# Last expert quad and last norm: the former combine and the gate rows moved ahead of the gates, and the norm's squares and roots handled another way

**Profile.** The page is one execution under the profiler, slowest core; times in us unless marked ns, Lnnn a source line. Parts: engine busy times, 40 slices in busy tenths (PEclk is TensorE's granted clock), DMA queues, the critical chain, the costliest instruction groups (busy, mean ns, idle before and its releaser), DMA issues.

```text
span 1158.6 us, 13913 instructions
## 1 busy us (share of the span) xinstructions
PE 837.3 (72%) x5890; PEld 435.9 (38%) x5890; DVE 154.4 (13%) x418; ACT 152.3 (13%) x338; POOL 67.9 (6%) x86
## 2 busy tenths in 40 slices
PE   9999999575656474838699899855656464656497
PEld 8555684141313131303354576332312121221235
DVE  1142431000000000000014534100000000000002
ACT  2245131000000000000010344000000000000001
POOL 0010120000000000000001542000000000000000
PEclk9999999796869696969799999987778878787898
DMA  9942758999999999999999457999999999999993
GB/s 378 421 188 77 290 218 360 428 427 427 428 429 425 428 430 427 426 430 429 426 425 421 172 198 290 424 429 427 429 427 425 430 427 429 427 428 428 428 428 142
DMA packets 37089, 438.08 MB, mean 378 GB/s; under 512 B 4144, under 2 KB 5168, under 8 KB 10288
## 3 DMA queue, kind: packets, MB, share of 16 engines
q1 hardware_dynamic: 36464, 434.92, 89.6%
q10 hardware_dynamic: 576, 2.44, 0.5%
HBM read 436.30 MB, written 1.05 MB: 377 GB/s over the span
## 4 chain that ended last, share of the span: by engine, by line
PE 44%; DMA 43%; issue 6%; DVE 2%; SPq 2%; POOL 1%; ACT 1%; POOLq 0%; DVEq 0%; ACTq 0%
PE bank L1147 19%; DMA ring<-in_w_up 9%; PE bank L874 8%; DMA arena<-in_w_up 8%; DMA ring<-in_w_down 7%; DMA arena<-in_w_gate 7%; DMA ring<-in_w_gate 7%; DMA arena<-in_w_down 5%; PE bank L1020 4%; PE bank L910 2%; SPq L414 2%; PE bank L1288 1%; PE bank L853 1%; PE bank L1100 1%; PE bank L882 1%
## 5 line engine op out<-in xcount | busy, mean ns | idle before, releaser
L1147 PE MATMUL bank<-ring,hg 128*32 128x512 f32 x1792 | 291.7, 708 | 267.6 <-DMA arena<-in_w_gate 74.4
L1147 PEld LDWEIGHTS bank<-ring,hg 128*32 128x32 f32 x1792 | 77.0, 127 | 455.2 <-issue 364.3
L1147 PE MATMUL bank<-arena,hg 128*32 128x512 f32 x256 | 141.0, 714 | 0.0
L1147 PE MATMUL bank<-ring,arena 128*32 128x512 f32 x704 | 105.7, 630 | 29.6 <-DMA ring<-in_w_down 16.9
L874 PE MATMUL bank<-ring,hg 128*128 128x512 f32 x224 | 98.9, 595 | 0.0
L1648 DVE TENSOR_TENSOR arena<-arena,bank 128x512 f32<-128x512 f32 x16 | 11.0, 688 | 541.0 <-PE bank L1147 541.0
L1020 PE MATMUL bank<-arena,ring 128*128 128x256 f32 x256 | 64.1, 388 | 1.4 <-ACT arena L822 1.4
L1147 PEld LDWEIGHTS bank<-ring,arena 128*32 128x32 f32 x704 | 29.1, 115 | 88.7 <-issue 75.5
L1147 PE MATMUL bank<-arena 128*32 128x512 f32 x192 | 59.8, 613 | 1.4 <-ACT arena L733 1.4
L874 PEld LDWEIGHTS bank<-ring,hg 128*128 128x128 f32 x224 | 41.7, 190 | 49.0 <-issue 48.5
L1100 PEld LDWEIGHTS bank<-arena,hr 128*128 128x128 f32 x448 | 51.1, 192 | 11.7 <-issue 11.7
(11 more groups left out here) (206 smaller groups left out, 664.3 us busy)
## 6 DMA issues: line engine op xcount, KB each, us to landing
ring<-in_w_up SPq DMA_DIRECT2D x56, 2048.0 KB, 21.7
ring<-in_w_gate SPq DMA_DIRECT2D x50, 2048.0 KB, 20.1
ring<-in_w_down SPq DMA_DIRECT2D x48, 2048.0 KB, 20.3
arena<-in_w_down SPq DMA_DIRECT2D x8, 2048.0 KB, 10.1
arena<-in_w_up SPq DMA_DIRECT2D x8, 2048.0 KB, 29.3
arena<-in_w_gate SPq DMA_DIRECT2D x8, 2048.0 KB, 27.6
ring<-w_ab SPq DMA_DIRECT2D x6, 2048.0 KB, 30.9
arena<-in_w_down SPq DMA_DIRECT2D x12, 1024.0 KB, 27.0
```

What stands on the lines that cost most here:

```text
L1147: op = pe.matmul(dst[rows, :], lhsT[:, q, rows], unit[s][:, q, cols], start=(q == 0), stop=(q == steps - 1))
```

**Timings so far.**

| What | Value |
|---|---|
| Median of 3 runs | 1161.84 us |
| The profiled execution | 1160.42 us, span 1158.6 us |
| PE busy | 837.3 us (72%) |
| Bytes moved, mean rate | 438.08 MB, 378 GB/s (427 to 430 GB/s in the slices of the quads) |
| Layer 0, last quad: ups start | 574.15 us, for 12.07 us |
| Layer 0: four downs start at | 588.43, 592.59, 596.69, 601.40 us |
| Layer 0: fillers behind the first three combines | 1.09 us each |
| Layer 1's first projection (L1288) starts at | 605.09 us |
| Layer 1: hT copies of the last norm start, output multiplies start, end of span | 1144.54, 1152.55, 1158.6 us |

**Task.**

```python
def rms_norm(x, g):
    y = xf * lax.rsqrt(jnp.mean(jnp.square(xf), axis=-1, keepdims=True) + EPS)
    return (y * g.astype(jnp.float32)).astype(x.dtype)
...
def expert_block(args):          # D_MODEL 1024, D_EXPERT 512
    xb, e = args
    h = jax.nn.silu(xb @ w_gate[e]) * (xb @ w_up[e])
    return h @ w_down[e]
...
for layer in range(DEPTH):       # DEPTH 2
    h = h + mix.astype(h.dtype)
    ff = hierarchical_moe(rms_norm(h, ffn_norm_g[layer]), ...)
    h = h + ff.astype(h.dtype)
return rms_norm(h, final_norm_g)
```

**Change tried.** In the last quad of both layers the former combine and `last_weights` are placed ahead of the gates, with 24 filler matmuls behind them; ScalarE copies the rows of `last_weights` ahead of the last silu; and the four fillers between the last experts are gone. In the last norm, squares of chunk k and chunk k+4 are added in pairs (two pairs on GpSimd, two on VectorE), so that TensorE sums four chunks and not eight; five fillers follow. The root is spread by a matmul whose stationary operand is the root broadcast along its columns and whose moving operand is the identity, with no diagonal made; this form is used by the first norm too. Not shown below are the removals of the diagonal's buffer and of its semaphore.

```diff
@@ -612,6 +610,9 @@
             sum_squares(3)
             inverse_rms(3)
             experts(1)
+            for k in range(2):
+                pool.wait_ge(squares, SQUARES[4] + 2 * k + 2)
+                pool.tensor_tensor(squared[:, k, :], squared[:, k, :], squared[:, k + 4, :], ALU.add).then_inc(summed, 1)
             inverse_rms(4)
...
@@ -765,11 +766,11 @@
                     copy_hidden(i)
                 copy_high(last)
                 copy_weights(last)
-                silu(last)
                 act.wait_ge(m["pickT"], n)
                 for pair in range(2):
                     op = act.activation(flat(last_wT[:, 2 * pair:2 * pair + 2, :]), bank[4 + pair][:], ACT.Copy)
                 op.then_inc(m["pickT_sb"], 1)
+                silu(last)
                 copy_hidden(last)
                 for e in range(QUAD):
                     act.wait_ge(m["used"], 3 * last + 3 + e)
...
@@ -862,10 +863,10 @@
                 op.then_inc(ms_done, 1)
 
             def spread_rms(n, t):
-                pe.wait_ge(diag_done, n // 4 + 1)
+                pe.wait_ge(rooted, n + 1)
                 for b in range(NB):
-                    op = pe.matmul(t[:, b * P:(b + 1) * P], ones[:], rms_diag[:, b, :], start=(b == 0), stop=True,
-                                   skip_group_check=True)
+                    op = pe.matmul(t[:, b * P:(b + 1) * P], rstd[:, n, b:b + 1].broadcast_to([P, P]), ident,
+                                   start=(b == 0), stop=True, skip_group_check=True)
                 op.then_inc(spread_done, 1)
 
             def project(dst, unit, steps=range(NB * KD)):
...
@@ -900,6 +901,7 @@
                 else:
                     for k in range(KD):
                         if u == 1 and k == KD // 2:
+                            pe.wait_ge(early_in, 16)
                             spread_rms(0, bank[5])
                         if u == 0:
                             for j, ks in enumerate(FIRST_CHUNKS):
...
@@ -1217,6 +1219,10 @@
                 def quad(i, place, first=False, second=False, final=False):
                     if not first:
                         turn_weights(i)
+                    if final:
+                        combine(i)
+                        last_weights()
+                        stay_busy(24, ident, ones[:])
                     if first:
                         first_gates()
                         pe.wait_ge(once["fullest"], l + 1)
...
@@ -1228,8 +1234,6 @@
                         four(place, 0, bank[6], xeT, KD, slice(0, DE)).then_inc(m["used"], 1)
                         pe.wait_ge(m["pickT_sb"], i)
                     if final:
-                        combine(i)
-                        last_weights()
                         four(place, 1, bank[7], xeT, KD, slice(0, DE), strips=(0, 1))
                         four(place, 1, bank[7], xeT, KD, slice(0, DE), strips=(2, 3)).then_inc(m["used"], 1)
                     else:
...
@@ -1250,8 +1254,6 @@
                     pe.wait_ge(m["hT"], i + 1)
                     if final:
                         for e in range(QUAD):
-                            if e:
-                                stay_busy(4, ident, last_y[:, 0, 0, :])
                             last_down(e, half)
                             last_combine(e)
                         return
...
@@ -1396,15 +1398,13 @@
             pe.wait_ge(cc["att"], SWA_HEADS // 2)
             out_proj_high(1, attT, slot_out(c_slot(4)), cc["out"], range(3, 4))
             experts(1)
-            for i, k in enumerate(ACT_LAST[0:4] + DVE_LAST + ACT_LAST[4:6]):
-                if k in ACT_LAST:
-                    pe.wait_ge(squares, SQUARES[4] + ACT_LAST.index(k) + 1)
-                else:
-                    pe.wait_ge(dve_chunks, KD // 2 + DVE_LAST.index(k) + 1)
+            for i, (k, done, count) in enumerate(((0, summed, 5), (1, summed, 6), (3, dve_chunks, 5), (2, dve_chunks, 6))):
+                pe.wait_ge(done, count)
                 for b in range(NB):
                     op = pe.matmul(bank[4][:, SUMS + b:SUMS + b + 1], squared[:, k, b * P:(b + 1) * P], ones[:, 0:1],
-                                   start=(i == 0 and b == 0), stop=(i == KD - 1), skip_group_check=True)
+                                   start=(i == 0 and b == 0), stop=(i == 3), skip_group_check=True)
             op.then_inc(ms_done, 1)
+            stay_busy(5, ident, ones[:])
             spread_rms(4, bank[5])
...
@@ -1436,17 +1436,11 @@
                 dve.wait_ge(ms_done, n + 1)
                 dve.tensor_scalar(ms[:, n, :], t[:, SUMS:SUMS + NB], EPS, None, ALU.add).then_inc(ms_out, 1)
 
-            def rms_diagonal(n):
-                dve.wait_ge(rooted, n + 1)
-                for b in range(NB):
-                    op = dve.tensor_scalar(rms_diag[:, b, :], ident, rstd[:, n, b:b + 1], None, ALU.mult)
-                op.then_inc(diag_done, 1)
-
             for k in range(KD):
                 sum_squares(k)
             mean_out(0, bank[4])
             dve.wait_ge(early_in, 16)
-            rms_diagonal(0)
+            dve.wait_ge(rooted, 1)
             for b in range(NB):
                 dve.tensor_scalar(r_cos[:, b, :], cos[:, b, :], rstd[:, 0, b:b + 1], None, ALU.mult)
                 dve.tensor_scalar(r_sin[:, b, :], sin[:, b, :], rstd[:, 0, b:b + 1], None, ALU.mult)
...
@@ -1795,19 +1789,24 @@
                 op = dve.tensor_copy(hT[:, k, :], chunk_of(Y_BANKS, k))
             link(op)
             for k in DVE_LAST:
-                dve.scalar_tensor_tensor(out=squared[:, k, :], in0=hT[:, k, :], scalar=1.0 / D, in1=hT[:, k, :],
-                                         op0=ALU.mult, op1=ALU.mult).then_inc(dve_chunks, 1)
+                op = dve.scalar_tensor_tensor(out=squared[:, k, :], in0=hT[:, k, :], scalar=1.0 / D, in1=hT[:, k, :],
+                                              op0=ALU.mult, op1=ALU.mult)
+            link(op)
+            dve.tensor_tensor(squared[:, 3, :], squared[:, 3, :], squared[:, 7, :], ALU.add).then_inc(dve_chunks, 1)
+            dve.wait_ge(squares, SQUARES[4] + 6)
+            dve.tensor_tensor(squared[:, 2, :], squared[:, 2, :], squared[:, 6, :], ALU.add).then_inc(dve_chunks, 1)
             for k in DVE_LAST:
-                dve.tensor_scalar(hg[:, k, :], hT[:, k, :], gains[:, 4, k:k + 1], None, ALU.mult).then_inc(dve_chunks, 1)
+                op = dve.tensor_scalar(hg[:, k, :], hT[:, k, :], gains[:, 4, k:k + 1], None, ALU.mult)
+            op.then_inc(dve_step, 1)
+            steps[0] += 1
             mean_out(4, bank[4])
-            rms_diagonal(4)
             dve.wait_ge(spread_done, 2)
             by = bank[5][:, 0:S].unsqueeze(1).broadcast_to([P, 2, S])
             for j in range(4):
                 if j < 3:
                     dve.wait_ge(scaled, SCALED[4] + 2 * j + 2)
                 else:
-                    dve.wait_ge(dve_chunks, KD)
+                    dve.wait_ge(dve_step, steps[0])
                 dve.tensor_tensor(outT[:, j:KD:4, :], hg[:, j:KD:4, :], by, ALU.mult).then_inc(out_ready, 1)
```

More of the change, by code:

```diff
@@ L238, in hybrid_trunk @@
         gn_sum, gn_rstd = small(NB, RET_HEADS), small(NB, RET_HEADS)
-        rms_diag = tmp[:, 0:NB * P].rearrange("p (b c) -> p b c", b=NB)
         spot = {}
@@ L271, in hybrid_trunk @@
         rooted = sem("rooted")
-        diag_done = sem("diag_done")
         spread_done = sem("spread_done")
```

**Estimate beforehand.** The stream of weights was taken to set the last quad's pace; layer 1's 3.8, layer 0's 2.2 and the norm's 2.1 us sum to 8.1, so 1153.7 us, taken as 1154.2 for slower pair adds; range 1151.0 to 1158.0.

**After the run.** Change in run time: -0.24%.

The changed kernel took 1158.07 us, the median of 12 runs (1155.57 to 1161.44), beside 1160.86 us for the kernel before on the same chips (12 runs, 1159.16 to 1163.07). The ratio is 0.9976, with a 95% interval of 0.9966 to 0.9986: 2.8 us faster, where 7.6 us were forecast. The profiled execution took 1157.36 us, with a span of 1155.5 us, 3.1 us shorter than before.

What follows compares the result with a forecast made beforehand.

Steps and rivals of the forecast that it cites:

- layer 0's gain of 2.2 us: Layer 0, same sequence as layer 1: gains 2.2 us, since the next projection then waits for its own weights.
- the last norm's 2.1 us: Last norm: 1.4 us from halved TensorE sums plus 0.7 us from the diagonal's step and a warmer spread.
- 3.3 us of fillers in layer 1: Between the last experts: three filler groups cost 1.09 us each, 3.3 us in all, and go.
- the landing of the last weights near 1137 us: Stretch of the downs: at 209 GB/s the last weights land near 1137, just ahead of the last down's new start.
- Moving the combine ahead of the gates: Last quad: work hidden in the 12.22 us wait; ups end at 1126.4 instead of 1126.88, a gain of 0.5 us.
- The second half of the ups: Last quad of layer 1: takes 6.4 us after the last up lands at 1120.0, ending at 1126.4.
- Combine and rows: Last quad of layer 1: combine and gate rows take 4.45 us, 1109.64 to 1114.09, and fit in the gates' wait.
- end 2 us earlier: Gates of the last quad: with the clock kept up in the wait, they end about 2 us earlier.
- The limit by the landing of layer 1's first projection weights: After layer 0: the next projection waits for its own weights, near 603, not 605.09.
- The way to the other side: New 3.5 us gap between ups' halves lets clock fall, costing 2 us or more a layer; time stays 1160.5 us.
- The halved sums: Last norm: TensorE's 4.77 us of sums halve but start about 1 us later, gaining 1.4 us.
- The diagonal's step and a warm spread: Last norm: the diagonal's step and a warmer spread give 0.7 us.

**Why the prediction was wrong.**

The forecast was 1154.2 us, 7.6 us less than before; the changed kernel took 1158.07, 2.8 us less. The step that fails most is layer 0's gain of 2.2 us, and next to it the last norm's 2.1 us: neither is seen in the time.

**The main cause.** What made the kernel 2.8 us faster is the removal of the four filler matmuls that stood between the last four experts' downs. Taken out of the kernel before with nothing else changed, they gave a ratio of 0.9967 (0.9955 to 0.9979), 1156.92 us beside 1160.83; put back into the changed kernel, they left 0.9994 (0.9985 to 1.0003), 1160.36 us beside 1161.60. In layer 1 the stretch from the end of the ups to the end of the last combine fell from 17.60 to 14.83 us. The forecast had this at 3.3 us of fillers in layer 1, and the trace shows 2.77: the third combine took 1.65 us and not 1.15, and why is not shown. Nor was there much more to gain. The forecast put the landing of the last weights near 1137 us from a mean rate of 209 GB/s, but they landed at 1139.52 us before and at 1139.96 in the changed kernel, where the last down started at 1139.21 with the half that was there; with the norm's fillers left out it stood still for 0.35 us for the other half. By estimate from these times, without the 0.5 us the other half would have been due at 1139.7 us, 0.3 us ahead of its weights, and the gain would have been about 3.0 us. This step was right but for its size.

**Moving the combine ahead of the gates: forecast 0.5 us a layer, measured nothing.** That the last up's landing bounds the ups was seen rightly, but it bounded them before the change as well. In both kernels the ups of layer 1 ended 7.10 us behind that landing: it was at 1119.78 us before and they ended at 1126.88, it was at 1120.36 with the change and they ended at 1127.46. With combine, rows and ScalarE's order put back and the rest of the change kept, it was 7.10 us again (1120.42 and 1127.52), and the ratio was 0.9964 (0.9951 to 0.9977) against 0.9976 (0.9966 to 0.9986). Only in the kernel before with the new norm alone did TensorE come later than the stream: 7.66 us. So the move can save some tenths of a us in some executions, and the time shows nothing of it.

The gain of 0.5 us came from a term that was mis-sized. The second half of the ups was priced at 6.4 us, half of the 12.79 us of the two; alone it takes 7.06 us, because a step of two strips takes the same 0.43 us as a step of four (a pass of 64 records over all four strips took 7.07 us, 32 records over two strips 7.06), and because the two halves overlap where they meet. Before, ten weight loads came at once in that seam:

```profile
1119.24 0.12 PEld L1147 LDWEIGHTS bank<-ring,hg 128*32 128x32 f32 x2 [0.31 <-issue]
1119.67 0.72 PEld L1147 LDWEIGHTS bank<-ring,hg 128*32 128x32 f32 x10 [0.31 <-issue]
1120.71 0.12 PEld L1147 LDWEIGHTS bank<-ring,hg 128*32 128x32 f32 x2 [0.31 <-issue]
```

The Trainium skill, "TensorE: Matmul & The Clock Gate", Part 3 on packing small matmuls, says that matmuls in different column tiles of the array run at the same time; the equal 7.06 and 7.07 us agree.

Three terms ahead of the ups were off too, and the landing hid them. Combine and rows had been read as 4.45 us from a group that its window cut off; they took from 1108.67 to 1114.09 us, 5.42. The 24 fillers took 5.62 us and not 6.96, and still ran 1.4 us past the landing of the gates' last weights (1102.23 against 1100.80). And the gates did not end 2 us earlier: they became 1.32 us shorter (7.07 us at a granted clock of 1.00, 8.39 before) but started 1.36 us behind their weights, where it had been 0.14, so they ended at 1109.23 us and not at 1108.74, with weights that landed 0.59 us later in this profile.

**Layer 0: forecast 2.2 us, measured nothing.** This is the step that failed most. The limit by the landing of layer 1's first projection weights was right: the projection started at 603.22 and not 605.09 us, 1.87 us earlier. But TensorE had sat idle for 1.86 us ahead of it, the granted clock then fell to 0.50 (1.2 GHz) from 604 to 606 us, and its first 24 matmul records took 12.26 us, not 10.54: 1.72 of the 1.87 us were given back. The forecast had named such a fall of the clock for the gap between the ups' halves, and not for this one. From the end of layer 0's ups to the second projection it was 33.52 and 33.46 us in the two profiles in which the clock fell here; 31.81 to 32.07 us in the three without the fillers between the experts in which it did not; and 32.64 to 33.75 us in the three with these fillers. So the fall took back all that their removal gives in layer 0.

That the clock was the cause is shown by seven fillers in the gap, and nothing else changed: the 24 records took 10.46 us, and the stretch 32.01. Still the kernel took 1158.37 us beside 1161.60 (0.9983, 0.9972 to 0.9993). At most about 1 us of the 1.5 can have reached the end; TensorE waited 3.58 us and not 2.88 for the weights of the gates of layer 1's second quad. So a second step of the forecast, that layer 0's gain is passed on to the end, has nothing to bear it out, and what takes the rest is open. The Trainium skill, "TensorE: Matmul & The Clock Gate", section "HAM oscillation — how this bites in real kernels", tells of a wait for DMA after which the next matmuls run at half clock; this trace agrees, with 0.50 behind a wait of 1.86 us.

**The stream of layer 1 is nearly fixed once it runs.** From the first gates of the second quad to the landing of the last up there were 373.46 to 374.11 us in all eight profiles, with either order of the combine. TensorE's busy time between 740 and 1081 us ranged from 197.90 to 207.04 us in them, with the clock: the stream does not follow it.

**The last norm: forecast 2.1 us, measured 0.7 us at most.** By itself the new norm gave a ratio of 1.0003 (0.9994 to 1.0012). Both of its terms were too large. The halved sums did start about 1 us later, as was said, but they took 2.65 us from first to last, so that they ended 4.16 us behind the first copy of hT and not 5.20: 1.04 us gained, not 1.4, and only 0.1 us in the profile in which the clock had fallen to 0.50 during the sums (5.09). The diagonal's step and a warm spread, forecast at 0.7 us, gave -0.2: from the end of the sums to the first output multiply it was 2.81 us with the old norm and 3.03 with the new. The five fillers meant for that ran when the granted clock had just fallen, took 2.27 us, and held the spread 0.94 us behind the root. Without them it started 0.05 us behind the root, and root to output took 1.32 us, not 2.04, though the ratios did not tell the two apart (0.9973, 0.9963 to 0.9983, without them). The whole stretch from first copy to first output multiply was 8.01 us with the old norm, and 7.19, 7.43, 8.22, 8.32 and 6.65 us in five profiles of the new one, long where the clock fell during the sums.

**The forecast as a whole.** It added three gains. Of 3.8 + 2.2 + 2.1 us the profile kept 2.2 (2.77 less the 0.58 by which the stream stood later) + 0 + 0.9. The way to the other side that it named, the clock falling between the halves, came about in part and cost nothing. In layer 1 both halves took 7.06 us; with the fillers between the experts put back the first took 8.61 us there. In layer 0 the first half took 8.76 us behind a wait of 2.72 us. Each time it ended ahead of the next landing:

```profile
568.93 8.76 PE L1149 MATMUL bank<-ring,hg 128*32 128x512 f32 x32 [2.72 <-DMA ring<-in_w_up]
578.62 7.06 PE L1149 MATMUL bank<-ring,hg 128*32 128x512 f32 x32 [0.93 <-DMA ring<-in_w_up]
```

**What to carry to other kernels.**

Work hidden in a wait pays only if what it stood in front of was not itself waiting: ask first when the last input of the next stage lands, and how long that stage takes from there alone, since half of a pipelined pair is longer than half of the pair's time. Fillers that keep the clock up belong in a wait, and should end before it does (here 24 of them ran 1.4 us past it); between steps that are ready they are plain cost (here 1.09 us a group, three groups). When a stage is shortened ahead of a wait for weights, price the matmuls behind the wait at the lower clock too. And a group in a timeline that begins near the edge of its window may have lost its first records: here 1 us of the combine was hidden so.

**What the runs showed of the hardware.**

- Two column strips of 32 at a time take as long a step (0.43 us) as four. Two such passes that follow without a wait overlap: 12.22 us for both, 12.73 to 13.04 us where the last unit of the second landed near the seam, and 14.12 us (2 x 7.06) of work when a wait parts them.
- An idle time of 1.86 us ahead of a projection was followed by a granted clock of 0.98 from 602 to 604 us and 0.50 from 604 to 606 us, where it started at 603.22, and one of 1.77 us by the same 12.26 us for the 24 records; behind one of 1.31 us they took 10.57. In layer 1 of the changed kernel idle times of 1.46 and 2.65 us were followed by none, yet one of 2.71 us, with the fillers between the experts put back, by 0.61 from 1111 to 1115 us. The length of one wait didn't tell which it would be.
- Fillers with the clock at or near 0.50 took 0.45 to 0.50 us each (2.27 and 2.48 us for five), where 4 took 1.16 us at full clock, so fillers begun too late hold up what they were meant to speed up.
